# Routing scores read straight from their PSUM bank instead of through a copy in SBUF

**Profiler page.** How to read it: one execution, slowest core, us unless ns; L and a number is a source line. 1 busy time by engine, 2 the same in 40 slices (tenths; PEclk the granted TensorE clock), 3 DMA queues, 4 the chain that set the end, 5 groups by cost and what they waited for, 6 DMA issues and landing times.

```text
span 1666.2 us, 12735 instructions
## 1 busy us (share of the span) xinstructions
PE 1389.1 (83%) x3756; PEld 664.6 (40%) x3756; DVE 1055.7 (63%) x2408; ACT 662.9 (40%) x1713; POOL 602.6 (36%) x529
## 2 busy tenths in 40 slices
PE   8999979898877889988877788898677788788775
PEld 3444445453333344443333334453333343343322
DVE  0003247776766777776777677677877776677654
ACT  0222225763333358633332376543332333333322
POOL 0000014444344444443434433344444343443541
PEclk9999999999899899998988999999888999999999
DMA  8214359999999999999999999899999999999995
GB/s 284 109 58 144 127 189 390 385 415 414 412 411 414 416 421 415 409 416 412 411 417 416 416 415 382 334 404 417 411 413 416 416 408 416 415 422 422 416 423 216
DMA packets 122934, 610.16 MB, mean 366 GB/s; under 512 B 11617, under 2 KB 44401, under 8 KB 57201
## 3 DMA queue, kind: packets, MB, share of 16 engines
q0 software_dynamic: 73728, 536.90, 78.5%
q1 hardware_dynamic: 49136, 72.44, 12.4%
HBM read 607.21 MB, written 2.10 MB: 366 GB/s over the span
## 4 chain that ended last, share of the span: by engine, by line
PE 42%; DMA 37%; DVE 8%; ACT 7%; issue 3%; POOL 3%; SPq 0%; DVEq 0%; POOLq 0%; ACTq 0%
DMA ring<-in_experts_dram,idx 36%; PE bank L740 23%; PE bank L536 5%; PE bank L539 4%; DVE ring L1181 4%; POOL ring L514 3%; PE bank L708 3%; PE bank L682 2%; ACT small L945 1%; ACT diag L951 1%; PE bank L590 1%; PE bank L619 1%; ACT L941 1%; PE bank L603 1%; ACT L834 1%
## 5 line engine op out<-in xcount | busy, mean ns | idle before, releaser
L740 PE MATMUL bank<-ring,diag 128*128 128x512 f32 x1856 | 923.7, 645 | 252.0 <-ACT diag L951 242.9
L514 POOL DMA_INDIRECT ring<-in_experts_dram,idx x512 | 599.7, 1171 | 1033.5 <-PE bank L740 672.9
L740 PEld LDWEIGHTS bank<-ring,diag 128*128 128x128 f32 x1856 | 363.8, 204 | 740.0 <-issue 384.1
L1181 DVE CUSTOM_DVE_ANT_0 ring<-ring,linear_sb 128x1024 f32<-128x1024 f32 x256 | 311.4, 1222 | 199.8 <-DMA ring<-in_experts_dram,idx 199.1
L1181 DVE CUSTOM_DVE_ANT_0 ring<-ring,x_first 128x1024 f32<-128x1024 f32 x256 | 309.9, 1222 | 161.7 <-DMA ring<-in_experts_dram,idx 160.7
L941 ACT ACTIVATE small<-small 128x2 f32<-128x2 f32 x256 | 51.9, 203 | 671.1 <-DVE small L1181 670.0
L951 ACT ACTIVATE diag<-ident,small 128x128 f32<-128x128 f32 x464 | 163.6, 395 | 8.4
L945 ACT ACTIVATE small<-small 128x1 f32<-128x1 f32 x512 | 122.8, 287 | 8.4
L708 PE MATMUL bank<-wst,x1T 128*128 128x256 f32 x512 | 117.6, 383 | 0.5 <-DVE rt L1117 0.5
L708 PEld LDWEIGHTS bank<-wst,x1T 128*128 128x128 f32 x512 | 98.0, 192 | 26.3 <-issue 13.2
L941 ACT ACT_TABLE_LOAD x67 | 86.0, 1283 | 1.2
(11 more groups left out here) (157 smaller groups left out, 929.3 us busy)
## 6 DMA issues: line engine op xcount, KB each, us to landing
wst<-in_w_query_dram SPq DMA_DIRECT2D x32, 1024.0 KB, 25.1
wst<-in_w_out_dram SPq DMA_DIRECT2D x16, 1024.0 KB, 11.5
ring<-in_w_in_dram SPq DMA_DIRECT2D x4, 2048.0 KB, 11.8
ring<-in_experts_dram,idx POOLq DMA_INDIRECT x512, 12.8
ring<-in_xT_dram SPq DMA_DIRECT2D x4, 512.0 KB, 6.8
ring<-in_w_in_dram SPq DMA_DIRECT2D x4, 512.0 KB, 7.7
wst<-in_w_in_dram SPq DMA_DIRECT2D x1, 2048.0 KB, 19.9
out_dram<-acc SPq DMA_DIRECT2D x4, 512.0 KB, 8.7
```

Of the source, the lines that this page charges most:

```text
L514: g.indirect_dma_start(rows[s], None, experts, bass.IndirectOffsetOnAxis(ap=idx[:, col:col + 1], axis=0)).then_inc(landed[s], 16)
L740: mm = t.matmul(bank[n][:], diag[:, s, :], rows[s][:, D + n * 512:D + (n + 1) * 512], start=i == 0, stop=i == SLOTS - 1, skip_group_check= ...
L1181: ins = v.tensor_tensor_reduce(u, u, x_sb[b % 2], 1.0, 0.0, ALU.mult, ALU.add, dots[:, s:s + 1])
```

**Timings so far.**

- time, median of 3 runs: 1672.43 us (1671.85 to 1673.41)
- profiled execution, its own time: 1668.21 us
- its span: 1666.2 us
- PE busy: 1389.1 us (83%)
- DVE busy: 1055.7 us (63%)
- ACT busy: 662.9 us (40%)
- POOL busy: 602.6 us (36%)
- expert gathers (q0): 536.90 MB, 78.5% of 16 engines' span
- all DMA: 610.16 MB, mean 366 GB/s
- chain that ended last: PE 42%, DMA 37%, DVE 8%, ACT 7%

**Reference program.**

```python
def peer_ffn(x, w_query, sub_keys, expert_u, expert_v):
    xt = x.reshape(T, D)                                        # T = 512, D = 1024
    qry = (xt @ w_query).reshape(T, PEER_HEADS, 2, PEER_HALF)   # 8 heads, 2 halves of 128
    scores = jnp.einsum('thpc,hpnc->thpn', qry, sub_keys)       # 128 keys for each half
    s_top, i_top = lax.top_k(scores, PEER_TOPK)                 # 16 of 128, for each half
    cand = s_top[:, :, 0, :, None] + s_top[:, :, 1, None, :]    # 256 sums
    best, pos = lax.top_k(cand, PEER_TOPK)                      # 16 experts for a token and head
    idx = jnp.take_along_axis(cand_idx, pos, axis=-1)
    gate = jax.nn.softmax(best, axis=-1)
    # then for each token, over its 128 experts e:
    # out = sum_e gate_e * gelu(u_e . x) * v_e
```

**Modification.** The step `copy_scores` is gone. The first maximum, the index search and the replacement of each half read the scores in the PSUM bank; only the replaced copy `sc2` and all that follows is in SBUF, as before. VectorE gives the bank back (`sc_used`) after the replacement of the second half, that is in the step `top_2`, two steps after `scores`. The chain of a head is one step shorter, and its lead is 15 ticks instead of 16, so `top_1` and all steps behind it stay in their ticks, and `query` to `scores` come one tick later. The wait for VectorE's own earlier steps moves into `top16`.

```diff
-ROUTE = ["query", "copy_q", "query_T", "copy_qT", "scores", "copy_scores", "top_1", "top_2", "best", "gate_exp",
-         "pick", "routed"]
-QUERY_LEAD = 16
+ROUTE = ["query", "copy_q", "query_T", "copy_qT", "scores", "top_1", "top_2", "best", "gate_exp", "pick",
+         "routed"]
+QUERY_LEAD = 15
@@ opening
-        if step in ("copy_q", "copy_qT", "copy_scores"):
+        if step in ("copy_q", "copy_qT", "scores"):
             take(2)
@@ query, on TensorE
-                    pe.wait_ge(sc_copied, b * PH + h)
+                    pe.wait_ge(sc_used, b * PH + h)
@@ VectorE
-            def copy_scores(b, h):
-                dve.wait_ge(sc_done, b * PH + h + 1)
-                st.wait()
-                v.tensor_copy(sc, bank[ROUTE_BANK][:, 0:QW].rearrange("p (s n) -> p s n", s=2)).then_inc(sc_copied, 1)
-
-            def top16(src, src2, vals, where):
+            def top16(src, src2, vals, where, used=None):
+                st.wait()
                 st(v.max(vals[:, 0:8], src))
                 st.wait()
                 st(v.max_index(where[:, 0:8], vals[:, 0:8], src))
                 st(v.match_replace(src2, vals[:, 0:8], src, LOWEST))
                 st.wait()
+                if used is not None:
+                    dve.sem_inc(used, 1)
                 st(v.max(vals[:, 8:16], src2))
                 st.wait()
                 st(v.max_index(where[:, 8:16], vals[:, 8:16], src2))
 
             def top_half(b, h, s):
-                dve.wait_ge(sc_copied, b * PH + h + 1)
-                top16(sc[:, s, :], sc2[:, s, :], top[:, s, :], topi[:, s, :])
+                dve.wait_ge(sc_done, b * PH + h + 1)
+                top16(bank[ROUTE_BANK][:, s * P:(s + 1) * P], sc2[:, s, :], top[:, s, :], topi[:, s, :],
+                      sc_used if s else None)
```

More of the change, by code:

```diff
@@ L357, in hybrid_layer @@
         qT_sb = rt[:, 256:512].rearrange("p (s t) -> p s t", s=2)
-        sc = rt[:, 512:768].rearrange("p (s n) -> p s n", s=2)
         sc2 = rt[:, 768:1024].rearrange("p (s n) -> p s n", s=2)
@@ L392, in hybrid_layer @@
                              "x1_ready"))
-        x1T_done, x1T_copied, q_done, q_copied, qT_done, qT_copied, sc_done, sc_copied, best_ready, gexp, routed = (
+        x1T_done, x1T_copied, q_done, q_copied, qT_done, qT_copied, sc_done, sc_used, best_ready, gexp, routed = (
             sem(n) for n in ("x1T_done", "x1T_copied", "q_done", "q_copied", "qT_done", "qT_copied", "sc_done",
-                             "sc_copied", "best_ready", "gexp", "routed"))
+                             "sc_used", "best_ready", "gexp", "routed"))
         landed = [sem(f"landed{i}") for i in range(RING)]
@@ L1232, in _ @@
                     normalise(x_sb[arg % 2], arg, mv, rstd, rstd1, ln1, x1_ready)
-                elif step == "copy_scores":
-                    copy_scores(*arg)
                 elif step == "top_1":
```

**Predicted.** The prediction took the DMA gathers to bound the kernel where the change acts. VectorE's 2 to 13 us saving lay off the path and the early lead was lost, so 0 to 1 us less: 1671.5 us, range 1666 to 1676.

**Outcome.** The kernel now needs 1.0% more time.

The changed kernel takes 1690.12 us (median of 4 runs, 1688.02 to 1690.44) beside 1672.23 us (also of 4) for the kernel before on the same chip: 17.9 us slower, ratio 1.0103 with a 95% interval of 1.0086 to 1.0121. The ratios in this text are taken over all runs of both kernels and so differ a little from the quotient of the medians. The profiled execution took 1688.02 us with a span of 1686.0 us, 19.8 us more than the span before; the trace of the kernel before is of an execution of 1668.21 us, 4.0 us under its median, so some of what the two traces differ in is not the change's.

A forecast was written before the change was run, and what follows sets the result against it.

The forecast's parts named there:

- the shift of the ticks: Query, transposes and ScalarE's copies fall one tick later in the mixer; it might mend a DMA hole or open another.
- The sum: Over the whole kernel, VectorE's saving off the path and a lost lead at the start: 0 to 1 us less.
- the opening: At the kernel's start the first gather comes about 0.4 us earlier, lost as the fifth waits 18.42 us for TensorE's projections.
- slower case: A second hole in gathering, where ScalarE's copies and table loads meet in one tick: 1678 us; slower had chance 0.14.
- The gathers set the pace: Where the change acts, DMA share is 1.02 and 1.01, while VectorE is busy 70 of 100 us.
- None of it is on the path: VectorE's own saving, 2 to 13 us, only makes it wait longer for the same gathered rows.
- The price of reading the bank: Six VectorE operations per head reading the bank might each take 60 ns more: 11.5 us over 32 heads.
- The bank is still given back two ticks before the next query asks for it: VectorE's release of the scores' bank would still come two ticks ahead of the next query; no time given.
- What can move the time is the order: Later steps in the mixer might mend the 1040 to 1060 us hole, some 6 us (1667 us), or open another (1678 us).

**Why the prediction was wrong.**

The measured time is 1690.12 us, against a forecast of 1671.5 us in a range of 1666 to 1676 us, and slower had been given a chance of 0.14.

**The main cause.** The change shortened the route by a step and its lead from 16 to 15 ticks, which moved one 3.62 us product on TensorE, the query of head 2, from tick 0 to tick 1 of every block, and with it the 1 MB weight load that this query releases. In tick 0 the query filled a wait: the first values of a block can't start before the sums of the last block have left their banks. In tick 1 it stands behind that wait and between the first two ticks' values, at the moment when the ring of eight gathered rows is drained. With that query and its load put back in tick 0 the kernel took 1676.95 us, ratio 1.0029 (1.0013 to 1.0046), which takes back some 12 of the 17.9 us. With the shift alone, and the copy of the scores kept, it took 1687.81 us, ratio 1.0105 (1.0087 to 1.0123): the loss of the change without what the change is about. With the copy removed and the ticks left as they were it took 1673.07 us, ratio 1.0011 (1.0001 to 1.0021).

**The step that failed: the shift of the ticks was put at nothing.** The sum went by VectorE's work and the opening and gave 0 to 1 us less. The shift did not enter the sum. It was named only as a chance that could fall either way, and its slower case, 1678 us, lay outside the range. By itself it measured 16.4 us more.

**"The gathers set the pace"** was the reason for this, and it was carried too far. It was read from two stretches, 400 to 500 us and 1500 to 1600 us, where the DMA share is 1.02 and 1.01. Both lie inside a block, and it was used for the whole kernel. At the starts of the blocks the gathers wait for TensorE, 7.57 us at the start of block 2 in the kernel before. The busy time by stretch, granted clock, DMA share and GB/s at the end, from the first values of block 2 in the kernel before:

```profile
962.00:970.00 8.00, 7.97 (x24) 3.86 (x24) 6.99 (x16) 4.55 (x10) 4.15 (x4) 1.00 1.04 391
```

and in the changed kernel, over the same part of the block:

```profile
975.00:982.00 7.00, 6.35 (x9) 2.78 (x10) 6.65 (x16) 2.47 (x6) 0.94 (x1) 0.56 0.74 275
```

The DMA engines stayed full through the wait before, because the query's 1 MB weight load and the load of the next block's rows moved in it. A full share there says nothing of how much TensorE's order may slip. With the query in tick 0 and only its weight load held back, the share over the first 12 us of block 2 was 0.79, against 0.82 in the changed kernel and 1.01 with both put back. And with 3.6 us of extra products between the first two ticks' values of each block, and the loads in their old places, the share over those 12 us was 1.03, yet the kernel before took 1679.14 us, 7 us more, ratio 1.0049 (1.0033 to 1.0064). The same products ahead of the wait made the changed kernel no slower (1688.55 us).

**"None of it is on the path"** was right for VectorE. Its busy time fell by 10.4 us, inside the 2 to 13 us given, and bought nothing, as the run without the shift shows. The price of reading the bank was mis-sized: the estimate allowed 60 ns more for each of the operations, and the index search went from 285 to 290 ns and the replacement from 276 to 280 ns. The first maximum went from 289 to 294 ns, but the second maximum, which read SBUF in both kernels, took 295 ns in both, so those 5 ns need not be the bank's. The Trainium skill, page "Perfetto Trace Analysis", section "Optimizing Scalar/DVE Operations", gives VectorE an access overhead of about 60 ns on SBUF and 125 ns on PSUM; 65 ns of difference is not what these rows show, and the measurement decides.

**"The bank is still given back two ticks before the next query asks for it"** was right for the changed kernel, in whose trace no query waits for VectorE. With the bank held one tick longer still the ratio was 1.0011, and in block 0 the query of head 2 did wait for it, 2.90 us.

**The opening.** The first gather was to come 0.4 us earlier. It came at 194.14 us instead of 194.01 us in the two traces. It was said that such a lead would be lost, and nothing hung on it.

**"What can move the time is the order"** named the right cause, and failed in its size and its direction. The shift was taken as a chance that falls either way, one hole of 6 us mended or one opened, by ScalarE's copies and table loads, with 1678 us as the strongest slower case. The plan repeats in every block, so a step that lands badly does so at every block start; and it was a product of TensorE that landed badly. The order of steps around the one place where each block must wait could have been written out from the plan: query ahead of the values before, behind them after. The trace of the kernel before had both the query (3.62 us at 955.34) and the wait that was left behind it (3.07 us).

**What of the loss is shown, and what is open.** Of 17.9 us, some 12 go with the place of the one query and its load. How these divide is shown in part.

- The place of work on TensorE: 3.6 us of products put between the first two ticks' values make 7 us by themselves.
- The place of the load: with only the 1 MB load held back, the kernel with the query put back went from 5.6 us over its reference (1676.95 us) to 8.1 us over its own (1680.22 us), with intervals that overlap. The dip in the DMA share came back in full, so the dip by itself does not cost what the changed kernel lost.
- The clock: in block 0 the first 8 products took 6.47 us after 7.23 us of idle time, and 3.67 us in the kernel before, which is 2.8 us. In blocks 1 to 3 they took 5.58 to 6.42 us after waits of 7.3 to 7.6 us, and 5.37 to 6.73 us after waits of 3.1 us in the kernel with work between the values, so there the longer wait shows no loss of its own. An additional query as a filler in the wait gave nothing back (1688.55 us), but in blocks 1 to 3 it left the clock as low, and in block 0 it delayed the first values by 1.7 us, so it doesn't settle the clock's share.

With the query put back 5.6 us are left, and 1.7 us with all steps in their old ticks. Some 4 us thus seem to go with the later ticks of the other steps, though the intervals (1.0013 to 1.0046 and 1.0001 to 1.0021) overlap. Which step it is was not tried. ScalarE, which the prediction suspected, is not ruled out: its copies of the queries wait 85.7 us for TensorE with the query put back, and 39.1 us without the shift.

**What to carry to other kernels.**

A kernel that is bound by DMA over most of its span can be bound by an engine's order at a few places in each repetition, and a lead counted in ticks moves every step that hangs on it, and every load that such a step releases. Before a step is added to or taken from such a plan, write out the order of the in-order engine around each place where it must wait (the change of a block, a drained ring) and see what work and what loads fill that wait now. If something is saved in the chain, keep an empty step in its place first and move the ticks by themselves: here the two halves measured 1.0011 and 1.0105.

**What was not expected of the hardware.**

The index search over 128 numbers took 290 ns from PSUM and 285 ns from SBUF, and the replacement 280 ns and 276 ns.

A full DMA share over a stretch in which TensorE waited (1.04 at 391 GB/s) was the work of a 1 MB load that happened to move there. With the query that releases it kept ahead of the wait and the load alone held back, the share fell to 0.77 at 249 GB/s (975 to 980 us). That cost some 2.5 us of 1677 us, with intervals that overlap.

After a wait of 3.1 us the first products of a block mostly did not run at full clock either. 8 products of 128x512, which take 3.60 us at full clock, took 5.37 to 6.73 us after it in one kernel, and in the kernel before 16 of them took 7.13, 7.13 and 10.01 us in the three blocks that have this wait. In the kernel without the shift they took 9.97, 8.83 and 8.83 us.
